# Mixture-of-experts results added into the residual rows by indirect accumulating stores, in place of a gather in the last stage

### What does this kernel compute?

```python
logits = xt @ router_w + router_b
top_v, top_i = lax.top_k(logits, TOP_K)            # 4 of 32 experts for each token
gate = jax.nn.softmax(top_v, axis=-1)
...
def block(args):                                   # tokens of one expert
    toks, gts, e = args
    h = xt[toks] @ w_up[e] + b_up[e]
    glu = jnp.minimum(h[:, ::2], SWIGLU_LIMIT)
    lin = jnp.clip(h[:, 1::2], -SWIGLU_LIMIT, SWIGLU_LIMIT)
    act = glu * jax.nn.sigmoid(SWIGLU_ALPHA * glu) * (lin + 1.0)
    y = act @ w_down[e] + b_down[e]
    return y * gts[:, None]
...
out = jax.ops.segment_sum(ys.reshape(n_slots, d), slot_tok, num_segments=n_tok)
h = h + out
return _rmsnorm(h, final_g)
```

### What does the change do?

Routing now computes the gates tile by tile and scatters pairs (token number, gate) into token_d. The lists have 128 more entries for each expert, initialized to pairs (pad row, gate 0), and h_d and xn2_d have 288 pad rows, zeroed at the start of the kernel. In the expert stage, VectorE multiplies the results by the gate while it takes them out of PSUM; GpSimd keeps the pairs of the current item in own, and adds the result rows into h_d by indirect DMAs with an add. The order of GpSimd's chain is now: gather of item i+1, add of item i, wait until the add has landed, copy the pairs, load the list of item i+2. The last stage loads h_d, normalizes and stores; ys_d, the gather from it, and the computation of its addresses in the routing stage are gone.

```diff
 NE = 32
 TOPK = 4
 SLOTS = P + P // 2
-NSLOT = T * TOPK + SLOTS
+ROOM = T + P
+PADS = NE * ROOM // P
 MAXI = T * TOPK // SLOTS + NE
 LEVELS = [1, 2, 4, 8, 16, 32]
 NEG = -1.0e30
...
         ident = sb("ident", [P, P])
-        xn2_d = nc.dram_tensor("xn2_d", (T, D), f32).ap()
-        h_d = nc.dram_tensor("h_d", (T, D), f32).ap()
-        token_d = nc.dram_tensor("token_d", (NE * T + 2 * P, 1), u32).ap()
+        xn2_d = nc.dram_tensor("xn2_d", (T + PADS, D), f32).ap()
+        h_d = nc.dram_tensor("h_d", (T + PADS, D), f32).ap()
+        token_d = nc.dram_tensor("token_d", (NE * ROOM + 2 * P, 2), u32).ap()
         att_d = nc.dram_tensor("att_d", (P, CT, T), f32).ap()
-        ys_d = nc.dram_tensor("ys_d", (NSLOT, D), f32).ap()
-        pad_d = nc.dram_tensor("pad_d", (P, 2), u32).ap()
+        pad_d = nc.dram_tensor("pad_d", (P, 2, 2), u32).ap()
         item_d = nc.dram_tensor("item_d", (P, 5), i32).ap()
         bup_d = nc.dram_tensor("bup_d", (4 * NE, 2, 512), f32).ap()
         bdn_d = nc.dram_tensor("bdn_d", (2 * NE, 2, 512), f32).ap()
...
                     link(pool.affine_select(out=ident[:, :], in_=ident[:, :], compare_op=ALU.not_equal, fill=1.0,
                                             base=0, pattern=[[-1, P]], channel_multiplier=1))
                     pool.sem_inc(s_id, 1)
+                    link(pool.memset(dist[:, :], 0.0))
+                    link(pool.iota(empty.bitcast(i32)[:, :, 0], [[1, PADS]], base=T, channel_multiplier=0))
+                    pool.sem_inc(s_pad, 1)
                     link(pool.memset(ones[:, :], 1.0))
                     link(pool.memset(same[:, :, :], 1.0))
                     for n in range(len(LEVELS) + 1):
...
                         sp.dma_start(lqk[:, n, :], A[k][0].partition_broadcast(P)).then_inc(s_par, 16)
                     sp.dma_start(rb_b[:, :], A["router_b"][0].partition_broadcast(P)).then_inc(s_par, 16)
-                    sp.wait_ge(s_id, 1)
-                    n0 = NE * T // P + 2
-                    sp.dma_start(token_d.rearrange("(p n) a -> p (n a)", p=P),
-                                 starts[:, 0:n0].bitcast(u32)).then_inc(s_slot0, 16)
+                    sp.wait_ge(s_pad, 1)
+                    sp.dma_start(token_d[0:NE * ROOM, :].rearrange("(p n) a -> p n a", p=P), empty).then_inc(s_slot0, 16)
+                    sp.dma_start(token_d[NE * ROOM:NE * ROOM + 2 * P, :].rearrange("r a -> (r a)").unsqueeze(0),
+                                 dist[0:1, 0:4 * P].bitcast(u32)).then_inc(s_slot0, 16)
+                    for rows in (h_d, xn2_d):
+                        flat = rows[T:T + PADS, :].rearrange("r d -> (r d)").rearrange("(p n) -> p n", p=P)
+                        for a in range(0, PADS * D // P, 512):
+                            b = min(a + 512, PADS * D // P)
+                            sp.dma_start(flat[:, a:b], starts[:, 0:b - a]).then_inc(s_slot0, 16)
                     for n in range(2, NW):
                         sp.wait_ge(s_pj, n - 1 if n < NC_ + 2 else NC_ + 8)
                         weights(n)
...
                         act.wait_ge(o_ssq, j + 1)
                         act.wait_ge(o_t, j + 1)
                         act.activation(xn2T[:, :, :].rearrange("p k n -> p (k n)"), pair(2), ACT.Copy).then_inc(o_te, 1)
-                    act.wait_ge(o_dv, 1)
-                    act.activation(gates[:, :, :], gates[:, :, :], ACT.Exp).then_inc(o_ex, 1)
+                        if j >= 1:
+                            gate(j - 1)
+                    gate(NT - 1)
                 @block.gpsimd
                 def _(pool):
...
                         if n % TOPK == 0:
                             pool.wait_ge(o_pl, n // TOPK + 1)
                         pool.indirect_dma_start(token_d[:, :], bass.IndirectOffsetOnAxis(place_u[:, n:n + 1], 0),
-                                                tokid[:, n // TOPK:n // TOPK + 1], None).then_inc(o_sc, 16)
+                                                pairs[:, n // TOPK, n % TOPK, :], None).then_inc(o_sc, 16)
                 @block.vector
                 def _(dve):
...
                         link(dve.tensor_tensor(pl4[:, :, :], OH[:, TOPK * j:TOPK * (j + 1), :],
                                                sv[:, j, :].unsqueeze(1).to_broadcast([P, TOPK, NE]), ALU.mult))
                         link(dve.tensor_reduce(sf[:, TOPK * j:TOPK * (j + 1)], pl4[:, :, :], AX.X, ALU.add))
+                        dve.wait_ge(o_ex, j + 1)
+                        link(dve.reciprocal(gx[:, j, TOPK:TOPK + 1], gx[:, j, TOPK + 1:TOPK + 2]))
+                        dve.tensor_scalar(pair_gate[:, j, :, 1], gx[:, j, 0:TOPK], gx[:, j, TOPK:TOPK + 1], None, ALU.mult)
                         dve.tensor_copy(place_u[:, TOPK * j:TOPK * (j + 1)], sf[:, TOPK * j:TOPK * (j + 1)]).then_inc(o_pl, 1)
                     def mix_rest(j, half):
...
                     link(dve.tensor_tensor(base[:, :], inc[:, :], nit[:, :], ALU.subtract))
                     link(dve.tensor_scalar(base[:, :], base[:, :], float(SLOTS), None, ALU.mult))
-                    link(dve.tensor_tensor_scan(first[:, :], ones[:, 0:NE], cnt[:, :], 0.0, ALU.mult, ALU.add))
-                    link(dve.tensor_tensor(first[:, :], first[:, :], cnt[:, :], ALU.subtract))
-
-                    link(dve.tensor_tensor(tmp[:, :], first[:, :], e_T[:, :], ALU.subtract))
-                    link(dve.tensor_tensor(sv[:, :, :], sv[:, :, :], tmp[:, :].unsqueeze(1).to_broadcast([P, NT, NE]), ALU.add))
-                    v4 = OH[:, :, :].rearrange("p (t k) e -> p t k e", k=TOPK)
-                    link(dve.tensor_tensor(v4, v4, sv[:, :, :].unsqueeze(2).to_broadcast([P, NT, TOPK, NE]), ALU.mult))
-                    link(dve.tensor_reduce(sf[:, :], OH[:, :, :], AX.X, ALU.add))
-                    link(dve.tensor_copy(slots_u[:, :], sf[:, :]))
-
                     link(dve.tensor_scalar(tmp[:, :], inc[:, :], p_io[:, 0:1], None, ALU.is_le))
                     link(dve.tensor_reduce(it[:, 0:1], tmp[:, :], AX.X, ALU.add))
                     link(dve.tensor_scalar(it[:, 0:1], it[:, 0:1], float(NE - 1), None, ALU.min))
                     link(dve.tensor_scalar(tmp[:, :], e_io[:, :], it[:, 0:1], None, ALU.is_equal))
                     link(dve.tensor_tensor(cnt[:, :], cnt[:, :], base[:, :], ALU.add))
-                    link(dve.tensor_tensor(first[:, :], first[:, :], base[:, :], ALU.subtract))
-                    link(dve.tensor_tensor(first[:, :], tmp[:, :], first[:, :], ALU.mult))
-                    link(dve.tensor_reduce(it[:, 5:6], first[:, :], AX.X, ALU.add))
                     link(dve.tensor_tensor(base[:, :], tmp[:, :], base[:, :], ALU.mult))
                     link(dve.tensor_reduce(it[:, 6:7], base[:, :], AX.X, ALU.add))
                     link(dve.tensor_tensor(tmp[:, :], tmp[:, :], cnt[:, :], ALU.mult))
...
                     def out_dn(i, nb, d):
                         dve.wait_ge(e_used, used(i, 10 + d))
                         if d == 0:
-                            dve.wait_ge(e_yd, 48 * i + 16)
+                            dve.wait_ge(e_ow, i + 1)
+                        cols = slice(512 * d, 512 * (d + 1))
+                        ins = dve.tensor_scalar(yb[:, 0, cols], PS[:, 2 * d, :], own_gate[:, 0, 1:2], None, ALU.mult)
                         if nb == 2:
-                            dve.tensor_copy(yb[:, d, 0, :], PS[:, 2 * d, :])
                             dve.wait_ge(e_fo, 6 * i + 5 + d)
-                            dve.tensor_tensor(yb[0:HB, d, 1, :], PS[0:HB, 2 * d + 1, :], low[:, :], ALU.add).then_inc(e_dn, 1)
+                            dve.tensor_tensor(yb[0:HB, 1, cols], PS[0:HB, 2 * d + 1, :], low[:, :], ALU.add).then_inc(e_sum, 1)
+                            dve.wait_ge(e_sum, 2 * i + d + 1)
+                            ins = dve.tensor_scalar(yb[0:HB, 1, cols], yb[0:HB, 1, cols], own_gate[0:HB, 1, 1:2], None, ALU.mult)
                         else:
-                            dve.tensor_copy(yb[:, d, 0, :], PS[:, 2 * d, :]).then_inc(e_dn, 1)
+                            dve.sem_inc(e_sum, 1)
+                        ins.then_inc(e_dn, 1)
                     dve.memset(bias[:, :, :].bitcast(f32), 0.0).then_inc(e_zero, 1)
                     dve.sem_inc(e_dn, 2)
...
                         for b, rows in ((0, slice(0, P)), (1, slice(0, HB))):
                             pool.indirect_dma_start(xg[rows, b, :], None, xn2_d[:, :],
-                                                    bass.IndirectOffsetOnAxis(idx[rows, b:b + 1], 0)).then_inc(e_gt, 16)
+                                                    bass.IndirectOffsetOnAxis(idx[rows, b, 0:1], 0)).then_inc(e_gt, 16)
                     def indices(i):
-                        src = token_d[bass.ds(field(pool, i, 4, 0, NE * T), 2 * P), :].rearrange("(b p) a -> p (b a)", p=P)
-                        with nc.allow_non_contiguous_dma(reason="token indices, 1 KiB"):
```

(133 more changed lines are left out.)

### What does the profiler show before the change?

The page is one execution under the profiler, slowest core; times in us unless marked ns, Lnnn a source line. Parts: engine busy times, 40 slices in busy tenths (PEclk is TensorE's granted clock), DMA queues, the critical chain, the costliest instruction groups (busy, mean ns, idle before and its releaser), DMA issues. The chain is left out here.

```text
span 3027.3 us, 40232 instructions
## 1 busy us (share of the span) xinstructions
PE 2641.0 (87%) x13616; PEld 2168.2 (72%) x13617; DVE 1946.7 (64%) x2640; ACT 1433.7 (47%) x1700; POOL 453.4 (15%) x407
## 2 busy tenths in 40 slices
PE   6999776799899688399999999999999999999960
PEld 5887653688778667278778777877877887777750
DVE  5210284655664344469778878967878997776657
ACT  3211376322332121257656656756756775555541
POOL 3000000422332002301001101110101110000113
PEclk9999898899999788599999999999999999999985
DMA  3111000000000042569869867977968996666647
GB/s 95 49 49 42 15 19 25 1 1 1 1 1 1 16 176 77 178 232 360 276 223 308 296 222 270 371 247 249 345 216 299 371 370 226 215 221 210 235 134 312
DMA packets 275347, 526.39 MB, mean 174 GB/s; under 512 B 19841, under 2 KB 50818, under 8 KB 275138
## 3 DMA queue, kind: packets, MB, share of 16 engines
q1 hardware_dynamic: 254402, 461.25, 44.4%
q0 software_dynamic: 20864, 64.03, 5.9%
HBM read 488.38 MB, written 36.85 MB: 173 GB/s over the span
## 5 line engine op out<-in xcount | busy, mean ns | idle before, releaser
L1724 DVE TENSOR_TENSOR wl<-raw,wh 128x2048 fp32r<-128x2048 f32 x390 | 891.3, 2286 | 114.4 <-ACT wh L1663 105.6
L1663 ACT ACTIVATE wh<-raw 128x2048 fp32r<-128x2048 f32 x390 | 745.6, 1913 | 106.8 <-PE PS L1601 59.4
L1597 PE MATMUL PS<-wh,xt 128*128 128x512 f32 x2048 | 674.2, 395 | 13.4 <-DVE wl L1724 5.0
L1597 PEld LDWEIGHTS PS<-wh,xt 128*128 128x128 f32 x2048 | 386.7, 189 | 96.3 <-issue 9.6
L1597 PE MATMUL PS<-wl,xt 128*128 128x512 f32 x1024 | 400.4, 391 | 0.0
L1597 PE MATMUL PS<-wh,at 128*128 128x512 f32 x1024 | 348.1, 401 | 37.6 <-issue 19.6
L1597 PEld LDWEIGHTS PS<-wh,at 128*128 128x128 f32 x1024 | 192.1, 188 | 86.6 <-issue 23.2
L1597 PEld LDWEIGHTS PS<-wl,xt 128*128 128x128 f32 x1024 | 193.8, 189 | 38.5
L1601 PE MATMUL PS<-wh,xt 128*128 128x512 f32 x544 | 211.6, 389 | 0.0
L1601 PE MATMUL PS<-wl,xt 128*128 128x512 f32 x544 | 211.6, 389 | 0.0
L1674 ACT ACTIVATE at<-PS 128x256 fp32r<-128x256 f32 x196 | 60.6, 345 | 307.0 <-PE PS L1628 307.0
(11 more groups left out here) (360 smaller groups left out, 4663.7 us busy)
## 6 DMA issues: line engine op xcount, KB each, us to landing
raw<-in_exp_w_up_dram SPq DMA_DIRECT2D x262, 1024.0 KB, 6.6
raw<-in_exp_w_down_dram SPq DMA_DIRECT2D x128, 1024.0 KB, 5.2
ys_d<-yb POOLq DMA_DIRECT2D x66, 256.0 KB
win<-in_w_in_dram SPq DMA_DIRECT2D x26, 512.0 KB, 3.9
xo<-in_x_dram SPq DMA_DIRECT2D x8, 512.0 KB, 5.4
h_d<-xo SPq DMA_DIRECT2D x8, 512.0 KB, 3.8
xn_d<-xn SPq DMA_DIRECT2D x8, 512.0 KB, 4.0
hh<-h_d SPq DMA_DIRECT2D x8, 512.0 KB, 8.4
```

The lines of the kernel that those rows point to most:

```text
L1597: ins = pe.matmul(PS[:, to, :], left[0][:, k, x_, :], (wh, wl)[w_][:, u % NSPL, n, :], start=(k == 0 and x_ == w_), stop=False)
L1663: act.activation(wh[:, u % NSPL, :, :], raw[:, u % NRAW, :, :], ACT.Copy).then_inc(e_hi, 1)
L1724: dve.tensor_tensor(wl[:, u % NSPL, :, :], raw[:, u % NRAW, :, :], wh[:, u % NSPL, :, :].bitcast(f32), ALU.subtract).then_inc(e_lo, 1)
```

### What were the times without the change?

| what | before |
|---|---|
| time, median of 3 | 3029.54 us (3026.84 to 3033.14) |
| profiled execution: time, span | 3028.82 us, 3027.3 us |
| busy share PE / DVE / ACT / POOL | 87% / 64% / 47% / 15% |
| mean granted TensorE clock | 0.939 |
| items of the expert stage | 32: 17 of two blocks, 15 of one |
| PE waits for gathered rows (xg) after the first item | none listed |
| load of one 512 KB tile of h_d in the last stage, issue to landing | 8.4 us |
| load of one 512 KB tile of x, issue to landing | 5.4 us |
| store of one 512 KB output tile, issue to landing | 4.7 us |
| ScalarE square of one tile with its read-out (last stage) | 1.06 + 0.19 us |
| load of an index list (1 KB), issue to landing | 3.0 us |

### What was expected?

The expert stage was taken as bound by TensorE, with the last stage running alone. Terms -44 - 4 + 10 + 3 = -35 gave 2995 us; a few us for small stalls made it 2999, range 2984 to 3045.

### Faster or slower?

Change in run time: +3.4%.

The changed kernel takes 3132.46 us (median; 3131.10 to 3137.63) against 3028.38 us, a ratio of 1.0344 (95% interval 1.0331 to 1.0356). The page of the profiled execution, span 3129.3 us against 3027.3 us: busy time and share of each engine, then two groups by line (busy us, mean ns | idle before, and what ended it). PE is TensorE, PEld its weight loads, DVE VectorE, ACT ScalarE and POOL GpSimd.

A forecast was written before the change was run, and what follows sets the result against it.

The forecast's parts named there:

- The last stage: Final stage, running alone: without gather and weighted adds it falls from 83 to 39 us, saving 44.
- The routing tail: End of the routing stage: dropping the slot addresses shortens it by about 4 us.
- gate multiplications and pad rows: Added work of multiplying by gates and zeroing pad rows: 2 to 4 us more.
- The end of the loop: Before the last stage opens: indirect add, copy and another index load replace plain stores, 10 us more.
- The chain beside TensorE: GpSimd's DMA chain in one-block items: add, list, gather end some 28 us in, rows needed near 29.
- the terms 12, 4 and 11: GpSimd's chain in a one-block item: add 12 us, list 4, gather 11.
- the rival: Expert stage: add landing in 20 us stalls 15 one-block items 5 to 8 us each, about 3085; slower had chance 0.22.

### Why was the prediction wrong?

The forecast was 2999 us (2984 to 3045), a gain; the kernel took 3132.5 us, a loss. The main cause: in the changed kernel, the index list of the next item and then the gather of its rows are queued behind the landing of an indirect add (and of a 2 KB store sent behind it) that neither needs. In 14 of the 15 one-block items the rows come about 8.6 us too late (0.4 us in the first), 121.0 us of TensorE waits in all. With a third small buffer that frees list and gather from that wait, and with all adds kept, the kernel took 2982.96 us, 150 us less.

- **The last stage: right in size, in part by luck.** Taking the gather and the weighted adds away was put at 83 to 39 us; it went from 82.9 to 36.1 us, a gain of 46.8 us. A pair of tiles takes 4.75 us, not the 6.1 us that was read from a chain in which waits and other work lay between the small operations: 5 us less over four pairs. But the start, put at 9 us for two loads and two squares, takes 14 us, because the load of the final norm's weights now stands behind eight loads of h_d and the first normalization waits for it. The two misses cancel.
- **The routing tail: right in sign.** Dropping the slot addresses was put at 4 us. The item table is written at 1231.1 instead of 1236.0, and the first result comes 8.4 us earlier; the remaining 3.5 us were not traced, and kernels with the same routing code had their first result at 1328.9, 1330.8 and 1335.1, so 3.5 us are within what it varies by. The 2 to 4 us set down for gate multiplications and pad rows do not show: with the waits gone the loop takes 1595 us as before.
- **The end of the loop: right.** The last add, the copy and a useless list load were put at 10 us more before the last stage can open; it is 7.4 us.
- **The chain beside TensorE: this step failed.** The prediction saw the mechanism, but took as the likeliest case that the rows arrive 28 us into an item that needs them near 29. Both numbers were off, in opposite directions. The chain takes 32.0 us: 12.4 until GpSimd goes on from the add (12 were assumed; the add itself landed after 9.9, and a 2 KB store behind it, which was not counted, held the chain until 12.4), 2.3 for a copy and issue gaps that the terms 12, 4 and 11 left out, 6.7 for the list (4), 10.6 for the gather (11). And the need comes at 23.5 us. TensorE needs the rows 26.7 us into its item, not near 29, and the chain starts only when VectorE has put the last item's results in yb, when TensorE is 3.2 us into the next one. A margin of 1 us was in truth a deficit of 8.5.
- **Its price: near the rival's, for another reason.** The strongest way to the other side was told as 5 to 8 us a one-block item and 3085 us, if the add landed in 20 us. It landed in 9.9 us (median), so that the waits come near this price is luck. They are 8.1 us an item on average over the 15; the other 29 us of the loop's 149.8, which the rival had no term for, are the lower clock. In one such item the granted clock is 0.50 (1.2 GHz) from 2016 to 2022 after TensorE fell idle at 2011.2, and over the loop it is 0.96 against 1.00 before; TensorE's busy time in the loop rises from 1555.0 to 1583.7 us for the same matmuls. The Trainium skill (TensorE: Matmul & The Clock Gate, What's actually happening) lists an idle array at 1.2 GHz; the trace agrees: 0.50 during the wait. This part is not in proportion to the wait: with plain indirect stores in place of the adds, whose waits were 6.0 us on average, TensorE was busy for 1584.4 us, as long as here.
- **What is not the cause.** The adds, the gate multiplications on VectorE (its busy time in the loop is 19 us above that of the kernel before) and GpSimd's longer issues all remain in the kernel of 2982.96 us, whose loop takes 1595 us, as before the change. Nor is the serial order enough: with the order of the changed kernel but the direct stores of the kernel before, the time was 3032.53 us, since a list can then go out 6.9 us after the last stores instead of 14.7. It takes the order and the longer chain behind it. Plain indirect stores in place of the adds still took 3091.55 us, so most of the loss is there without the addition. Of the 7.8 us between 6.9 and 14.7, 2.5 are the small store behind the add, 0.9 the copy, and about 4.4 the later landing of an indirect DMA; no run took these apart.
- **Half a remedy gives half.** With only the list load moved ahead, and the gather still behind the add's landing, the rows were 2.6 us late and the time was 3029.83 us, the whole gain of the last stage spent on 35.4 us of waits, the clock, and the longer end of the loop.

One wait has to stay: two items can hold the same token, so an add must have landed before the next begins. The Trainium skill (DMA: Bandwidth & Descriptors, Rules for kernel authors) says that an accumulating DMA reads its destination first and writes it later, and that a write landing in between is lost unless one waits for the earlier semaphore. No run here tried to go without. But that orders add against add; the gather reads another tensor, and the wait came to cover it only because the pairs of the next item stayed in idx, into which the next list is loaded, until the add had let go of own.

### What carries over to other kernels?

When a change makes one link of a side chain longer, write the whole chain of the shortest iteration down from one event in the trace, with issue gaps, copies and small stores, and put beside it the moment at which the critical engine needs the result, counted from the same event. If the margin is smaller than the uncertainty of one DMA landing, take the stall as the likely case and price it for every iteration, with the low clock behind each wait. Then ask of every wait in the chain what data it protects: here a buffer of four words for each partition turned 3132 us into 2983 us.

### What did the runs show of the hardware?

- An indirect add of 128 rows of 4 KB keeps GpSimd 2.9 to 3.6 us and lands in 9.9 us (median of 49 adds, 17 of them of 64 rows; 5.9 to 11.1), under a stream of weights; as a plain indirect store it lands in 9.3 us (median). A direct store of 256 KB takes 0.6 us to issue, and the list load behind two direct stores of 128 KB went out 6.9 us after the first of them.
- A list of 2 KB took 6.7 us from its issue to the gather that waits for it where the DMA share was 1.0 or above (2002.46 to 2009.15). At 2048.80 the same load let the gather go 4.1 us after its issue, with a share of 0.76 (2049 to 2053). In one-block items the share is above 1.0 for most of the item (1.03 over 1930 to 1967 in the kernel before), so the list load is slowest just where the chain has the least room. The Trainium skill (DMA: Bandwidth & Descriptors, Issuing engines are not separate DMA queues) says that DMAs of all issuing engines interleave on the same 16 engines. The trace fits it, but no run took the weight stream away.
